# Dilated attention by pairs of heads, with queries grouped by remainder

**Profile.** The page is one execution under the profiler, slowest core; times in us unless marked ns, Lnnn a source line. Parts: engine busy times, 40 slices in busy tenths (PEclk is TensorE's granted clock), DMA queues, the critical chain, the costliest instruction groups (busy, mean ns, idle before and its releaser), DMA issues.

```text
span 3071.8 us, 40435 instructions
## 1 busy us (share of the span) xinstructions
PE 2922.8 (95%) x13857; PEld 2375.1 (77%) x13860; DVE 1750.8 (57%) x2176; ACT 1224.8 (40%) x2070; POOL 1073.0 (35%) x474
## 2 busy tenths in 40 slices
PE   7999999999899999998899999999899999899999
PEld 5767788877677888887668888888787887788887
DVE  7567676775656373674844444574566726553333
ACT  3574522224645232344632222565445653332221
POOL 1312344443223444443124444444103440144443
PEclk9999999999999999999999999999999999999999
DMA  6245263642012333332023333332002320033332
GB/s 214 76 158 185 82 204 102 194 137 84 21 55 82 96 96 96 90 90 62 8 62 96 96 96 96 91 91 90 29 1 77 91 79 4 28 96 96 96 93 92
DMA packets 366013, 278.91 MB, mean 91 GB/s; under 512 B 13490, under 2 KB 321075, under 8 KB 365875
## 3 DMA queue, kind: packets, MB, share of 16 engines
q1 hardware_dynamic: 364624, 276.77, 29.9%
q10 hardware_dynamic: 1251, 0.33, 0.0%
HBM read 274.96 MB, written 2.10 MB: 90 GB/s over the span
## 4 chain that ended last, share of the span: by engine, by line
PE 66%; DVE 4%; ACT 2%; issue 2%; POOL 0%; DVEq 0%; ACTq 0%; POOLq 0%
PE banks L1064 13%; PE banks L1059 12%; PE banks L1068 12%; PE banks L993 6%; PE banks L999 6%; PE banks L996 6%; PE banks L1382 1%; PE banks L968 1%; PE banks L1268 1%; PE banks L1452 1%; PE banks L1061 1%; PE banks L1350 0%; PE banks L1349 0%; PE banks L1348 0%; PE banks L1344 0%
## 5 line engine op out<-in xcount | busy, mean ns | idle before, releaser
L854 POOL TENSOR_TENSOR w_lo<-w_raw,w_hi 128x1024 fp32r<-128x1024 f32 (+1 forms) x423 | 1029.2, 2433 | 1840.2 <-ACT w_hi L1600 1839.2
L1600 ACT ACTIVATE w_hi<-w_raw 128x1024 fp32r<-128x1024 f32 (+1 forms) x424 | 445.6, 1051 | 1130.1 <-PE banks L1068 809.1
L993 PE MATMUL banks<-w_hi,h_hi 128*128 128x512 f32 x960 | 386.6, 403 | 8.6 <-ACT h_hi L1770 7.2
L999 PE MATMUL banks<-w_lo,h_hi 128*128 128x512 f32 x960 | 379.1, 395 | 0.7 <-POOL w_lo L854 0.7
L996 PE MATMUL banks<-w_hi,h_lo 128*128 128x512 f32 x960 | 378.3, 394 | 0.7 <-DVE h_lo L535 0.7
L1059 PE MATMUL banks<-h_hi,w_hi 128*128 128x512 f32 x1280 | 338.8, 392 | 6.1 <-ACT h_hi L1779 6.1
L1064 PE MATMUL banks<-h_lo,w_hi 128*128 128x512 f32 x1280 | 321.1, 391 | 2.5 <-DVE h_lo L535 2.4
L1059 PEld LDWEIGHTS banks<-h_hi,w_hi 128*128 128x128 f32 x1280 | 240.8, 188 | 63.3 <-issue 7.7
L1064 PEld LDWEIGHTS banks<-h_lo,w_hi 128*128 128x128 f32 x1280 | 240.2, 188 | 57.8 <-DVE h_lo L535 8.5
L1068 PE MATMUL banks<-h_hi,w_lo 128*128 128x512 f32 x1152 | 284.5, 389 | 0.0
L1068 PEld LDWEIGHTS banks<-h_hi,w_lo 128*128 128x128 f32 x1152 | 216.2, 188 | 44.9
(11 more groups left out here) (324 smaller groups left out, 4510.9 us busy)
## 6 DMA issues: line engine op xcount, KB each, us to landing
Z<-in_ada_w SPq DMA_DIRECT2D x64, 512.0 KB, 5.2
w_raw<-in_m_w_up SPq DMA_DIRECT2D x64, 512.0 KB, 3.9
w_raw<-in_m_w_down SPq DMA_DIRECT2D x64, 512.0 KB, 3.5
w_raw<-in_kv_w SPq DMA_DIRECT2D x48, 512.0 KB, 3.7
w_raw<-in_ffn_w_gate SPq DMA_DIRECT2D x44, 512.0 KB, 3.7
w_raw<-in_ffn_w_up SPq DMA_DIRECT2D x44, 512.0 KB, 3.7
tmp<-in_ada_w SPq DMA_DIRECT2D x32, 512.0 KB, 4.4
w_raw<-in_ffn_w_down SPq DMA_DIRECT2D x32, 512.0 KB, 3.6
```

The lines of the kernel that those rows point to most:

```text
L854: pool.tensor_tensor(wlo[j][:, 0:n], raw[j][:, 0:n], whi[j][:, 0:n], ALU.subtract).then_inc(s_wlo, 1)
L993: pe.matmul(t, hh, wh, start=k == 0, stop=False)
L999: mm = pe.matmul(t, hh, wl, start=False, stop=k == DC - 1)
L1600: act.activation(whi[par][:, 0:kc * P], raw[par][:, 0:kc * P], ACT.Copy).then_inc(s_whi, 1)
```

**Timings so far.**

- median of 3 runs: 3071.97 us (3071.59 to 3072.86)
- profiled execution: 3073.54 us, span 3071.8 us
- TensorE (PE) busy: 2922.8 us, 95%
- VectorE (DVE) busy: 1750.8 us, 57%
- ScalarE (ACT) busy: 1224.8 us, 40%
- GpSimd (POOL) busy: 1073.0 us, 35%
- wait of TensorE for cleared rows before the first maxima of a stage: 6.7 us
- a pair's reciprocal on VectorE: 3.35 us
- dilated stages, first scores to last values: 2185.6 to 2302.6 us and 2537.8 to 2654.8 us

**Reference program.**

```python
DIL_GROUPS = ((128, 1), (512, 4), (2048, 16))   # window, dilation

def dilated_group_attention(q, k, v, window, dilation):
    # query t attends t - j*dilation, j = 0..window/dilation
    ...
    s = jnp.einsum('znqhd,znkhd->znhqk', qb, kb) * (D ** -0.5)
    s = jnp.where(valid, s, -jnp.inf)
    m = jnp.max(s, axis=-1, keepdims=True)
    p = jnp.exp(s - m)
    den = jnp.sum(p, axis=-1)
    o = jnp.einsum('znhqk,znkhd->znqhd', p, vb) / den
    return o, m + jnp.log(den)

def dilated_mixer(x, norm_gain, w_q, q_gain, w_o, k_sh, v_sh, cos, sin):
    ...
    wts = jax.nn.softmax(jnp.stack(lses, axis=0), axis=0)    # over the three groups
    o = jnp.sum(wts[..., None] * jnp.stack(outs, axis=0), axis=0)
    return o.reshape(B, S, H * D) @ w_o
```

**Change tried.** Queries of groups 1 and 2 are now stored by remainder, as the keys were. The loop goes over pairs of heads, unrolled. High and low parts of the queries of a pair hold both heads side by side, each with zeros in the other head's rows, so that one product gives the scores of both. Maxima of groups 1 and 2 read only the 128 keys of the query's remainder; they and the scores of these groups come for both heads in one bank. As their maxima come by remainder, VectorE spreads them and a small matmul ("turn") puts them in the order of time; the diagonal is made twice, once in each order. High parts of groups 1 and 2 have tiles for this pair and the next. ScalarE takes over the copies of all values, and the reciprocal of the denominators becomes a logarithm and an exponential on ScalarE, where VectorE had a reciprocal. Of the diff, the new functions of TensorE are whole. Left out are semaphore names, removed lines, the masks, the rows that GpSimd clears (eight parts instead of four, the first two for the maxima of groups 1 and 2), and the short functions that copy parts, values and output. Also left out is ScalarE's loop, whose order for pair p is: take head 0 of p-1, exponential 0, take head 1 of p-1, high queries 1 of the next pair, exponential 1, high keys 1 and values 2, exponential 2, inverse of p-1 and high queries 2, exponential 3, high keys 2 and half of high queries 0, exponential 4, the other half and high keys 0, exponential 5, high output of p-1, exponential 6, values 0, exponential 7, values 1.

```diff
--- before.py
+++ after.py
+        def dil_q_high(g, p):
+            return whi[1][:, :] if g == 0 else qk[:, (4 * (p % 2) + 2 * (g - 1)) * S:(4 * (p % 2) + 2 * g) * S]
+        def dil_q_low(g):
+            return wlo[1][:, :] if g == 0 else qk[:, (6 + 2 * g) * S:(8 + 2 * g) * S]
+        def dil_k_high(g, p):
+            return key_high[:, :] if g == 0 else (yhi, ylo)[g - 1][:, (6 + p % 2) * S:(7 + p % 2) * S]
+        def dil_k_low(g, p):
+            k = 12 + 4 * g + p % NB
+            return ZR[:, k * S:(k + 1) * S]
+        def dil_rows(t, g, par, rows):
+            if g == 0:
+                return t[rows, par * S:(par + 1) * S]
+            return t[rows, :].rearrange("p (c h l) -> p c h l", c=NB, h=2)[:, :, par, :]
+        def dil_q(g, p, par):
+            z = zrows(HALF[par], 4 * g + p % NB)
+            return z.rearrange("p (c l) -> p c l", c=NB) if g else z
+        def dil_maxima(g):
+            return sums8[:, 8 * g:8 * g + 8]
+        DIL_BANKS = (0, 1, 2, 7)
+        BY_GROUP = {1: 1, 2: 2, 0: 3}
+        LOW_PARTS = {"k1": 1, "k2": 2, "q0": 3, "k0": 4, "q1": 5, "q2": 6}
...
-                panel(a["b_w_q_2"][0], g * D + half * S, 4 * g, S, a["b_q_gain_2"][0][g:g + 1, :], Q_SCALE, rope=True, fold="b_norm")
+                panel(a["b_w_q_2"][0], g * D + half * S, 4 * g, S, a["b_q_gain_2"][0][g:g + 1, :], Q_SCALE, rope=True, perm=g, fold="b_norm")
...
-            steps += [("bar", None), ("attn", dict(mode="dil", base=4 * half))]
+            steps += [("bar", None), ("dil", 4 * half)]
...
+        dil_turned = bank[2][:, P:P + 2 * NB]
+        def dil_quad(q):
+            if q < 4:
+                return 0, q // 2, ([(0, 256, 0, 0), (256, 256, 1, P)], [(0, 256, 2, 2 * P), (256, P, 3, 3 * P)])[q % 2]
+            return 1 + (q - 4) // 2, None, [(256 * i, 256, 2 * (q % 2) + i, None) for i in range(2)]
...
+            def dil(base):
+                e = dl
+                def fill(p, f):
+                    half, m = f % 2, bank[DIL_BANKS[f % 4]]
+                    g = f // 2 + 1 if f < 4 else 0
+                    pe.wait_ge(e["reduced"], past(8 * p + f - 3))
+                    if f == 2:
+                        pe.wait_ge(e["diagonal"], past(3 * p))
+                    if f in (0, 2, 4):
+                        pe.wait_ge(e["q_high"], past(3 * p + BY_GROUP[g]))
+                        pe.wait_ge(e["k_high"], past(3 * p + BY_GROUP[g]))
+                    q, k = dil_q_high(g, p), dil_k_high(g, p)
                     if g:
+                        pe.matmul(m.rearrange("p (s l) -> p s l", s=NB), identb[:, :], mask((M_C, M_B)[g - 1]).rearrange("p (o n) -> p o n", o=1).to_broadcast([P, NB, P]), start=True, stop=False)
+                        for i in range(4):
+                            c = 2 * half + i // 2
+                            mm = pe.matmul(m[:, i * P:(i + 1) * P], q[:, (4 * half + i) * P:(4 * half + i + 1) * P], k[:, c * P:(c + 1) * P], start=False, stop=i == 3)
+                    else:
+                        par = (f - 4) // 2
+                        for i in range(2):
+                            b = 2 * half + i
+                            n = 2 * P if b else P
+                            o = m[:, 256 * i:256 * i + n]
+                            pe.matmul(o, identb[:, :], masks_to(M_C + 1, n // P), start=True, stop=False)
+                            mm = pe.matmul(o, q[:, par * S + b * P:par * S + (b + 1) * P], k[:, (b + 1) * P - n:(b + 1) * P], start=False, stop=True)
+                    mm.then_inc(e["block_scores"], 1)
+                def turn(p):
+                    pe.wait_ge(e["rows_spread"], past(2 * p + 2))
+                    for par in range(2):
+                        mm = pe.matmul(dil_turned[:, NB * par:NB * (par + 1)], dil_spread[:, par * P:(par + 1) * P], minus_blocks, start=True, stop=True)
+                    mm.then_inc(e["max_turned"], 1)
+                def scores(p, q):
+                    g, par, regions = dil_quad(q)
+                    t, n = ST[q % 2], regions[-1][0] + regions[-1][1]
+                    qh, ql, kh, kl = dil_q_high(g, p), dil_q_low(g), dil_k_high(g, p), dil_k_low(g, p)
+                    if q in (0, 4, 6):
+                        pe.wait_ge(e["low"], past(6 * p + LOW_PARTS[("k0", "q1", "q2")[g]]))
+                    pe.wait_ge(e["probs"], past(8 * p + q - 1))
+                    if g:
+                        pe.matmul(t.rearrange("p (s l) -> p s l", s=NB), identb[:, :], mask((T_C, T_B)[g - 1]).rearrange("p (o n) -> p o n", o=1).to_broadcast([P, NB, P]), start=True, stop=False)
+                    else:
+                        pe.matmul(t[:, 0:n], identb[:, :], masks_to(T_C + n // P, n // P), start=True, stop=False)
+                    for c0, w, c, first in regions:
+                        at = 2 * c * P if g else par * S + first
+                        o, keys = t[:, c0:c0 + w], slice(c * P, (c + 1) * P)
+                        pe.matmul(o, kh[:, keys], qh[:, at:at + w], start=False, stop=False)
+                        pe.matmul(o, kh[:, keys], ql[:, at:at + w], start=False, stop=False)
+                        pe.matmul(o, kl[:, keys], qh[:, at:at + w], start=False, stop=False)
+                    if q in (0, 2):
+                        pe.wait_ge(e["diagonal"], past(3 * p + par + 2))
+                    if q == 4:
+                        pe.wait_ge(e["class_diagonal"], past(2 * p + 2))
+                    if g:
+                        mm = pe.matmul(t, onesr[:, :], kz_last[:, 2 * regions[0][2] * P:2 * regions[0][2] * P + S], start=False, stop=True)
+                    else:
+                        for c0, w, c, first in regions:
+                            mm = pe.matmul(t[:, c0:c0 + w], onesr[:, :], diag[:, par * S + first:par * S + first + w], start=False, stop=c == regions[-1][2])
                     mm.then_inc(e["scores"], 1)
+                def values(p, q):
+                    g, par, regions = dil_quad(q)
+                    pe.wait_ge(e["probs"], past(8 * p + q + 1))
+                    if q in (0, 2):
+                        pe.wait_ge(e["taken"], past(4 * p - 2 + 2 * par))
+                    if q in (0, 4, 6):
+                        pe.wait_ge(e["values_in"], past(3 * p + g + 1))
+                    for c0, w, c, first in regions:
+                        for h in (range(2) if g else [par]):
+                            own = c0 + h * P if g else c0
+                            width = P if g else w
+                            o = bank[5 + h].rearrange("p (l s) -> p s l", s=4)[:, c, :] if g else bank[5 + h][:, first:first + w]
+                            at = (g * NB + c) * VW + DH * h
+                            mm = pe.matmul(o, dil_vals[:, at:at + P], dil_probs[q % 2][:, own:own + width], start=g == 0 and c == 0, stop=g == 2 and c == NB - 1, skip_group_check=True)
                     mm.then_inc(e["values_added"], 1)
+                zero_rows_in(2)
+                for f in range(4):
+                    fill(base, f)
+                zero_rows_in(2)
+                for f in (4, 5):
+                    fill(base, f)
+                turn(base)
+                for f in (6, 7):
+                    fill(base, f)
+                zero_rows_in(4)
+                for p in range(base, base + NB):
+                    ahead = {2: [0], 3: [1], 4: [2, 3], 5: [4, 5], 6: [6, 7]} if p < base + NB - 1 else {}
+                    for q in range(8):
+                        scores(p, q)
                         if q:
+                            values(p, q - 1)
+                        if q == 6 and ahead:
+                            turn(p + 1)
+                        for f in ahead.get(q, []):
+                            fill(p + 1, f)
+                    values(p, 7)
...
+            def dil(base):
+                e = dl
+                def q_high(p, g, par):
+                    act.wait_ge(e["scores"], past(8 * p - 8 if g else 8 * p - 4))
+                    ins = act.activation(dil_rows(dil_q_high(g, p), g, par, HALF[par]), dil_q(g, p, par), ACT.Copy)
+                    if par:
+                        ins.then_inc(e["q_high"], 1)
...
+                def take(p, par):
+                    own, other = HALF[par], HALF[1 - par]
+                    act.wait_ge(e["values_added"], past(8 * p + 8))
+                    act.wait_ge(e["inverted"], past(p))
+                    act.activation(extra[own, :], bank[5 + par][other, :], ACT.Ln).then_inc(e["taken"], 1)
+                    act.wait_ge(e["output"], past(2 * p))
+                    act.activation(ytile[own, :], bank[5 + par][own, :], ACT.Copy).then_inc(e["taken"], 1)
+                def inverse(p):
+                    act.wait_ge(e["taken"], past(4 * p + 3))
+                    act.wait_ge(e["output"], past(2 * p - 1))
+                    act.activation(dil_inverse, extra[:, :], ACT.Exp, scale=-1.0).then_inc(e["inverted"], 1)
...
+            def dil(base):
+                e = dl
...
```

(225 more changed lines are left out.)

357 lines of the change are left out of this document (8 added, 349 removed).

**Effect.** Faster: a run takes 2.4% less time than it did.

The changed kernel takes 2999.19 us (median of 4 runs, 2998.41 to 3003.06) against 3072.41 us before: a ratio of 0.9761, 95% interval 0.9749 to 0.9774, 73 us less. The profiled execution has a span of 2997.9 us.

The account below looks back on a forecast made before the run. TensorE was taken to bound both dilated stages; 6.9 us a pair, 55 us over eight pairs, plus some 7 us at beginnings and ends, less 0.5 to 1 us of new waiting a pair, gave 3016 us, range 2996 to 3038.

Parts of the forecast that it names:

- TensorE bounds the stages: Both dilated stages: TensorE is the limit, busy 112.8 of 117.0 us, so the removed matmuls lie on the path.
- the saving of a pair: Each pair of heads in the dilated stages: 6.9 us less matmul work, 55 us over eight pairs, before new waiting.
- new waiting: In each pair, ScalarE's added copies and the next pair's maxima through VectorE cost 0.5 to 1 us.
- Maxima: Maxima of groups 1 and 2: four fills and four products at 0.7 us each, 3.7 us less a pair.
- Remainder quads: Quads of groups 1 and 2: 1.2 us instead of 2.08, 3.5 us less over a pair's four.
- The turning matmuls: Two added matmuls in each pair on TensorE, costing 0.3 us.
- price for ScalarE: ScalarE, with copies between exponentials and two buffers: about 16 us of work in a pair of about 22 us.
- other side: Copies and maxima order makes TensorE wait 8 us or more every pair: about 3085 us; chance of slower 0.06.
- Beginnings and ends: Around the stages: some 7 us saved, as clearing rows stops delaying first maxima and the reciprocal goes.
- the removed reciprocal: Beginning and end of stages: a 3.35 us reciprocal gives way to a ScalarE exponential, within the some 7 us.

**Why the kernel got faster, and by more than forecast.**

**Main cause.** The change takes matmul work from TensorE, which bounds both dilated stages: a pair of heads went from 28.9 to 20.8 us of TensorE's time and from a period of 30.3 to 21.4 us. Work was put back into the changed kernel in three runs, one kind in each. Products that take 3.84 us a pair, nearly the 4.1 us by which the maxima had shrunk, cost 21 us, some 7 us less than they take, since the clock was higher in that run. 128-column products in place of 256-column ones cost 21 us, with no column added. The strided diagonal cost 0.9 us a pair in the trace, some 7 us; by the kernel's time it was 5 us, which does not stand clear of the noise. Added up, these make about 49 of the 73 us that the change won, and in a pair 7.2 of 8.9 us. The rest, read from the traces alone, is cheaper scores of group 0, waits that went away, and shorter beginnings and ends.

**Direction and bound.** The forecast was 3016 us with a range from 2996 to 3038; 2999 us came, near the lower end. That TensorE bounds the stages held: products put back lengthened the period of a pair by 3.84 and 2.48 us, about the time that they take on TensorE.

**The step that failed is the saving of a pair.** The prediction had 6.9 us of work less and 0.5 to 1 us of new waiting, some 6.2 us net. It was 8.9 us. Maxima went from 6.56 to 2.5 us, 4.1 less where 3.7 were forecast (a fill takes 0.62 us, 0.7 was estimated). Remainder quads gave 3.6 against 3.5. The scores of group 0 were left out of the sum: they take 1.17 and 1.04 us a quad where they had taken 1.40 and 1.20, 0.8 us a pair. The turning matmuls took 0.4 us where 0.3 was forecast. That makes 8.1 us of work. And waiting had the wrong sign: it fell from 1.4 to 0.6 us a pair. The prediction counted what ScalarE and VectorE get to do, and not that TensorE had been waiting in every pair before, for the diagonal (up to 1.1 us) and for copies into high parts that the present pair still held. Its price for ScalarE was also too high: 13.1 us of work in a pair, not about 16. And its other side does not add up: waits of 8 us in each of eight pairs, the least that it named, set against the 62 us that it expected to win, give about 3074 us; 3085 would need more than 9 us.

**A term that was missing is the clock.** Eight pairs at 8.9 us would make 71 us, but from first scores to last values the two stages won 65, since the first pair of each gave only 7.3 and 4.8 us. There the changed kernel runs longer at a granted clock of 0.50: at the beginnings of the two stages TensorE works 24.7 us at that level, where it was 15.1 us before. A fill of maxima takes 1.20 us at that level and 0.62 at 1.00. Half of the difference, 4.8 us, is an estimate of what this cost. Without it the kernel would have taken about 2994 us, just under the range, so that the time stayed within it is by this estimate in part luck.

**Own tiles.** They are what keeps the waiting away, not the main gain: with one tile for the high parts of groups 1 and 2 the kernel took 3014 us, 15 us more than the changed kernel and still 59 less than before. A new wait of 1.5 us came at each of the six borders between pairs, and behind five of them some 20 us of TensorE's work ran at the lower clock, which by estimate cost 10 us.

**Beginnings and ends.** Forecast as some 7 us, and the traces show 8.8: TensorE reaches the first scores 2.8 us earlier in the first stage and 3.9 in the second, with a wait for cleared rows of 3.2 instead of 6.7 us, and the gap behind each stage is 1.05 us shorter. No run took one of them alone, so the share of the removed reciprocal is only argued. With the 65 us by which the two stages shrank this makes the 73 us.

**A 128-column product costs as much as one of 256**, 0.11 and 0.12 us from start to start, when each loads its own weights; making each 256-column product as two of 128 columns cost 21 us. By the Trainium skill, "TensorE: Matmul & The Clock Gate", section "LDWEIGHTS (loading the stationary operand)", a weight load takes its columns divided by 1.2 in ns, which for 128 columns is an estimate of 107 ns, and the section "Back-to-back issue gap" lets load and product together set the spacing; the trace agrees with a spacing of 0.11 us at 128 columns, though it records a load as 0.19 us, one overlapping the next. The same section gives about 81 ns for a sustained stream at 128 columns; here 0.11 us was measured, and that decides. That the load sets the spacing is not shown, since no run changed the loads alone.

**The strided diagonal** took 0.44 us for 512 columns and takes 0.23 contiguous. The Trainium skill, "SBUF — State Buffer", section "Door 1: The DMA port swizzle (why `[64,N]` ≈ `[32,N]`)", describes lines of 16 bytes and a penalty for each access to a new one. A stride of four fp32 values is such an access each time, and the trace agrees with nearly twice the time. The run shows the price of the stride; that the lines are its cause is argued.

**Rival.** If the new order and the tiles, and not the work, had won the time, work put back would have vanished in TensorE's waits. It did not: added products lengthened a pair by 3.84 us, and products split in two by 2.48 us. The order and the tiles have the 15 us above as their share. The unrolled loop, the copies moved to ScalarE, and the four parts together were not run by themselves.

**What to carry to other kernels.**

Where the matmul engine bounds a stage, count its instructions as well as its columns: two heads side by side with zeros in the other's rows made one 256-column product of two of 128 for nearly the price of one. Order the operands so that the engine at the limit reads them in a row, and pay for the reordering on an engine with time to spare: VectorE writes the reordered diagonal in 1.08 us a head, where 0.69 us is enough in the order of time. When work is taken from the engine at the limit, give the producers a second tile in the same step, and list the waits that the old kernel already has before adding new ones to a forecast.

**What the runs showed of the hardware.**

With one tile for the high parts, TensorE waited 1.5 us at each of six borders in streams of matmuls that were otherwise without a gap. Behind five of these waits the granted clock fell to 0.50, the lower level of 1.2 GHz, with TensorE busy again; behind the second, 26 us after the first, it stayed at 1.00. So a short wait can cost more than itself, and does not always.

At the beginning of a stage TensorE waited 3.2 us for cleared rows both in the changed kernel and in the one with added products in the maxima. Behind it TensorE worked 24.7 us at a granted clock of 0.50 over the two stages in the first, and 10.3 us in the second. So the 128 added products, 30.7 us by the period of a pair, cost 21 us in total: the clock paid back a part of them. Why it rose sooner in that run is not shown.
